# Last projection block by token tiles, with the routing of each tile beside it, and its last four weight slabs in small buffers

### What does this kernel compute?

```python
proj = rmsnorm(x, norm_mix_gain) @ w_in            # 1024 x 3072, six blocks of 512 columns
...
x = x + jnp.concatenate([ret, sgu], axis=-1) @ w_out   # 1024 x 1024, two blocks of 512 columns
h = rmsnorm(x, norm_ffn_gain)
group_logits = h @ w_rg + b_rg                     # 4 groups
gsel = one_hot(argmax(group_logits))
exp_logits = einsum('td,gde->tge', h, w_re) + b_re # 8 experts of each group
sel_logits = sum(exp_logits * gsel[:, :, None], axis=1)
top_v, top_i = top_k(sel_logits, 2)
...
y += (silu(h @ w_gate_up[g, e]) * (h @ w_up[g, e]) * gates) @ w_down[g, e]
out = rmsnorm(x + y, final_norm_gain)
```

### What was edited?

The last block (steps 56 to 63) is done one token tile after the other, all eight slabs for each, in 32 turns. The high and low parts of all eight slabs therefore lie in memory at once: the low parts of slabs 56 to 59 are made in place over their raw slabs, those of 60 to 63 over raw slabs in four small buffers that are idle then (the place of `spread_to`, `gain_row` in two halves, and `onehot`), and the high parts of 60 to 63 go where low parts lay. Transposes and logits of the tiles stand between the turns, the picks of tiles 0 and 1 are made during them, the weights of slots 1 to 3 are issued after the last raw slab, and the load of `gain_row` moves from the start of the program to the end of the dense stage.

```diff
+LATE = NSTEP - ND
+END = LATE + NT * ND
...
+        raw_lo = place("raw_lo", [P, RAW, R], F32R, arena)
+        late_at = [spread_at, gain_row_at, gain_row_at + 2 * KiB, onehot_at]
+        late_raw = [place(f"late_raw{i}", [P, R], F32, late_at[i]) for i in range(RAW)]
+        late_lo = [place(f"late_lo{i}", [P, R], F32R, late_at[i]) for i in range(RAW)]
...
-        beside += [(58 + t, ("xT", t, 0)) for t in range(NT)]
-        beside += [(NSTEP - 1, ("logits", t, 0)) for t in range(2)]
-        beside += [(NSTEP, ("xT", t, 1)) for t in range(2)]
-        beside += [(NSTEP, ("logits", 0, 1)), (NSTEP, ("xT", 2, 1)), (NSTEP, ("logits", 1, 1)),
-                   (NSTEP, ("xT", 3, 1))]
-        beside += [(NSTEP, ("logits", t, half)) for t in (2, 3) for half in range(2)]
-        beside += [(NSTEP, ("ranks",))]
+        beside += [(LATE + 4 + 2 * t, ("xT", t, 0)) for t in range(NT)]
+        beside += [(LATE + 9, ("logits", 0, 0)), (LATE + 11, ("xT", 0, 1)),
+                   (LATE + 13, ("logits", 1, 0)), (LATE + 15, ("logits", 0, 1)),
+                   (LATE + 18, ("xT", 1, 1)), (LATE + 20, ("logits", 2, 0)),
+                   (LATE + 22, ("logits", 1, 1)), (LATE + 26, ("xT", 2, 1)),
+                   (LATE + 28, ("logits", 3, 0)), (LATE + 29, ("logits", 2, 1)),
+                   (END, ("xT", 3, 1)), (END, ("logits", 3, 1)), (END, ("ranks",))]
...
+        def raw_user(g):
+            if g >= LATE + RAW:
+                return None
+            return None if g < ND else g - ND if g < ND + RAW else g - RAW
         def slot_user(g):
-            return None if g < ND else g - ND if g < ND + RAW else g - RAW
+            return g - ND if g >= LATE + RAW else g - RAW if g >= LATE else raw_user(g)
         def w_raw_of(g):
+            if g >= LATE + RAW:
+                return late_raw[g - LATE - RAW][:]
             return first_raw[:, g - RAW, :] if RAW <= g < ND else w_raw[:, g % RAW, :]
         def w_hi_of(g):
+            if g >= LATE + RAW:
+                return w_lo[:, g % RAW, :]
             return first_hi[:, g - RAW, :] if RAW <= g < ND else w_hi[:, g % RAW, :]
         def w_lo_of(g):
+            if g >= LATE:
+                return late_lo[g - LATE - RAW][:] if g >= LATE + RAW else raw_lo[:, g % RAW, :]
             return first_lo[:, g - RAW, :] if RAW <= g < ND else w_lo[:, g % RAW, :]
         def wait_raw(eng, g):
             if RAW <= g < ND:
                 eng.wait_ge(s_first[g - RAW], 16)
+            elif g >= LATE + RAW:
+                eng.wait_ge(s_late[g % RAW], 16)
             else:
                 eng.wait_ge(s_raw[g % RAW], 16 * (1 if g < RAW else g // RAW))
         def raw_loaded(g):
+            if g >= LATE + RAW:
+                return s_late[g % RAW]
...
-                if slot_user(g) is not None:
-                    sp.wait_ge(s_whi, slot_user(g) + 1)
-                    sp.wait_ge(s_wlo, slot_user(g) + 1)
+                if raw_user(g) is not None:
+                    sp.wait_ge(s_whi, raw_user(g) + 1)
+                    sp.wait_ge(s_wlo, raw_user(g) + 1)
...
-                if g == 57:
-                    aux.wait_read(sp, ("mT", NT - 2, 0))
-                    aux.wait_read(sp, ("mT", NT - 1, 0))
-                    gate(1, 1, s_wgu[0])
-                if g == 58:
-                    up(1, 1, s_wgu[0])
-                if g == 59:
-                    down(1, 1, s_wd[0])
-                if g == 60:
-                    gate(2, 2, s_wgu[1])
-                if g == 61:
-                    up(2, 2, s_wgu[1])
-            down(2, 2, s_wd[1])
-            gate_up(3, 3, s_wgu[1])
-            down(3, 3, s_wd[1])
+            aux.wait_read(sp, ("mT", NT - 2, 0))
+            aux.wait_read(sp, ("mT", NT - 1, 0))
+            for slot in (1, 2, 3):
+                gate_up(slot, slot, s_wgu[slot // 2])
+                down(slot, slot, s_wd[slot // 2])
             main.wait_full(sp, (NB - 1, NT - 1))
             gate_up(4, 4, s_wgu[2])
...
-                if g == 61:
-                    act.wait_ge(s_cleared, 16 * 2 * ND)
-                    for t in range(NT):
-                        main.wait_read(act, (NB - 2, t))
-                        half_squares(t, 0)
-                    act.activation(root_loaded[:], eps, ACT.Sqrt)
-                if g in (62, 63):
-                    read_aux(("xT", g - 62, 0), xT[:, half_rows(0), tokens(g - 62)])
-            for t in (2, 3):
+            act.activation(root_loaded[:], eps, ACT.Sqrt)
+            act.wait_ge(s_cleared, 16 * 2 * ND)
+            for t in range(NT):
+                main.wait_read(act, (NB - 2, t))
+                half_squares(t, 0)
                 read_aux(("xT", t, 0), xT[:, half_rows(0), tokens(t)])
             act.wait_ge(s_hbias, 1)
             for t in range(NT):
                 main.wait_read(act, (NB - 1, t))
+                if t == NT - 1:
+                    main.wait_full(act, (NB - 1, NT - 1))
                 half_squares(t, 1)
                 read_aux(("xT", t, 1), xT[:, half_rows(1), tokens(t)])
                 act.wait_ge(s_hss, NT + t + 1)
                 deviation(1, slice(t, t + 1), half_ss[:, 1, t:t + 1], half_ss[:, 2, t:t + 1])
-            act.wait_ge(s_rstd, 1)
-            main.wait_full(act, (NB - 1, NT - 1))
             for t in range(NT):
+                act.wait_ge(s_rstd, t + 1)
                 act.activation(hx[:, t, :], x[:, t, :], ACT.Copy, scale=stat[:, 5, t:t + 1]
...
-            pool.dma_start(gain_row[:], A["final_norm_gain"].partition_broadcast(P)).then_inc(s_gain, 16)
...
             main.wait_full(pool, (NB - 1, NT - 1))
+            pool.dma_start(gain_row[:], A["final_norm_gain"].partition_broadcast(P)).then_inc(s_gain, 16)
             own(pool.memset(xs[0][:], 0.0))
...
+            def residual(c, t):
+                item = (NB_IN + c, t)
+                main.wait_full(dve, item)
+                part = x[:, t, c * R:(c + 1) * R]
+                dve.tensor_tensor(part, main.bank(item)[:, :], part, ALU.add
+                                  ).then_inc(main.done(item), 1)
...
-                if g == 59:
-                    residual(0)
+            for t in range(NT):
+                residual(0, t)
             dve.wait_ge(s_hss, NT)
             dve.tensor_scalar(half_ss[:, 2], half_ss[:, 0], 1.0 / D, EPS, ALU.mult, ALU.add
                               ).then_inc(s_hbias, 1)
-            residual(1)
...
+            def route(t):
                 main.wait_full(dve, ("logits", t))
+                dve.wait_ge(s_rstd, t + 1)
                 own(dve.scalar_tensor_tensor(logit[:, t, 0:NE + G],
                                              main.bank(("logits", t))[:, 0:NE + G], rstd_of(1, t),
                                              brt[:], ALU.mult, ALU.add))
-            own.settle()
-            glog, elog = logit[:, :, NE:], logit[:, :, 0:NE].rearrange("p t (g e) -> p t g e", g=G)
+                own.settle()
+                own(dve.max(gtop[:, t, :], glog[:, t, :]))
...
+                dve.tensor_tensor(picked[:, t], pairs[:, t, 0], pairs[:, t, 1], ALU.add
+                                  ).then_inc(s_pick, 1)
             for t in range(NT):
-                own(dve.max(gtop[:, t, :], glog[:, t, :]))
-            own.settle()
-            for t in range(NT):
-                own(dve.max_index(gidx[:, t, :], gtop[:, t, :], glog[:, t, :]))
-            own.settle()
-            own(dve.tensor_tensor(gsel[:], along(const[:, C_I32:C_I32 + G], NT),
-                                  spread(gidx[:, :, 0], G), ALU.is_equal))
-            own.settle()
-            own(dve.tensor_tensor(emul[:], elog, spread(gsel[:], EPG), ALU.mult))
-            own.settle()
-            own(dve.tensor_reduce(slog[:], emul[:].rearrange("p t g e -> p t e g"), AX, ALU.add))
-            own.settle()
-            for t in range(NT):
-                own(dve.max(etop[:, t, :], slog[:, t, :]))
-            own.settle()
-            for t in range(NT):
-                own(dve.max_index(eidx[:, t, :], etop[:, t, :], slog[:, t, :]))
-            own.settle()
-            own(dve.scalar_tensor_tensor(eid[:], spread(gidx[:, :, 0], TOPK), float(EPG),
-                                         eidx[:, :, 0:TOPK], ALU.mult, ALU.add))
-            own.settle()
-            own(dve.tensor_tensor(pairs[:].rearrange("p t k e -> p (t k) e"),
-                                  along(const[:, C_I32:C_I32 + NE], NT * TOPK),
-                                  spread(eid[:].rearrange("p t k -> p (t k)"), NE), ALU.is_equal))
-            own.settle()
-            dve.tensor_tensor(picked[:], pairs[:, :, 0], pairs[:, :, 1], ALU.add
-                              ).then_inc(s_pick, 1)
+                residual(1, t)
+                if 0 < t < NT - 1:
+                    route(t - 1)
+                if t == NT - 1:
+                    route(NT - 2)
+                rstd(1, slice(t, t + 1), 1 + t + 1).then_inc(s_rstd, 1)
+            route(NT - 1)
...
```

(58 more changed lines are left out.)

### What did one profiled run look like?

The page is one execution under the profiler, slowest core; times in us unless marked ns, Lnnn a source line. Parts: engine busy times, 40 slices in busy tenths (PEclk is TensorE's granted clock), DMA queues, the critical chain, the costliest instruction groups (busy, mean ns, idle before and its releaser), DMA issues.

```text
span 519.5 us, 6524 instructions
## 1 busy us (share of the span) xinstructions
PE 451.1 (87%) x2246; PEld 284.2 (55%) x2246; DVE 237.9 (46%) x617; ACT 143.7 (28%) x244; POOL 81.8 (16%) x82
## 2 busy tenths in 40 slices
PE   4899999999999699992789999999999998787821
PEld 3688888888888588892333334433433433233320
DVE  3736838347845744127243245336434622011196
ACT  3464336344262532654001110111111010111014
POOL 1403535002500300011111020110110011100000
PEclk9899999999999899995579999999999999899975
DMA  8523398622122139954779999999999999997624
GB/s 312 176 67 98 101 375 266 204 89 62 62 81 81 40 112 399 380 219 187 285 303 375 413 422 417 417 419 419 419 417 420 421 419 420 417 419 291 237 95 162
DMA packets 33402, 141.80 MB, mean 273 GB/s; under 512 B 5809, under 2 KB 6081, under 8 KB 21088
## 3 DMA queue, kind: packets, MB, share of 16 engines
q1 hardware_dynamic: 28224, 132.13, 64.5%
q0 software_dynamic: 4720, 9.14, 5.1%
q10 hardware_dynamic: 432, 0.19, 0.1%
HBM read 134.04 MB, written 14.68 MB: 286 GB/s over the span
## 4 chain that ended last, share of the span: by engine, by line
PE 74%; SPq 8%; DVE 8%; DMA 7%; issue 2%; ACT 1%; DVEq 0%; POOLq 0%; ACTq 0%
PE ps_bank L1713 17%; PE ps_bank L1662 11%; PE ps_bank L1664 11%; PE ps_bank L1663 11%; PE ps_bank L1741 8%; DMA sb_wgu<-in_w_expert_up 5%; SPq L637 3%; PE ps_bank L1724 3%; PE ps_bank L1546 3%; PE ps_bank L1706 3%; SPq L644 2%; SPq L634 2%; PE ps_bank L1557 2%; PE ps_bank L1628 2%; DVE sb_x L1456 1%
## 5 line engine op out<-in xcount | busy, mean ns | idle before, releaser
L1713 PE MATMUL ps_bank<-sb_wgu,sb_xsT 128*64 128x512 f32 x512 | 123.4, 622 | 10.0 <-DMA sb_wgu<-in_w_expert_up 9.1
L1713 PEld LDWEIGHTS ps_bank<-sb_wgu,sb_xsT 128*64 128x64 f32 x512 | 38.7, 142 | 77.2 <-issue 76.9
L1662 PE MATMUL ps_bank<-sb_w_hi,sb_hT_hi 128*128 128x512 f32 x176 | 71.7, 407 | 2.2 <-DVE sb_w_lo L1072 2.2
L1664 PE MATMUL ps_bank<-sb_w_hi,sb_hT_lo 128*128 128x512 f32 x176 | 69.7, 396 | 0.0
L1663 PE MATMUL ps_bank<-sb_w_lo,sb_hT_hi 128*128 128x512 f32 x176 | 69.6, 396 | 0.0
L1741 PE MATMUL ps_bank<-sb_wd,sb_actT 128*64 128x512 f32 x256 | 60.3, 613 | 9.0 <-DVE sb_actT L1417 5.1
L1072 DVE SCALAR_TENSOR_TENSOR sb_w_lo<-sb_w_raw,sb_gmix,sb_w_hi 128x512 fp32r<-128x512 f32 x44 | 38.2, 887 | 50.8 <-ACT sb_w_hi L770 50.7
L1411 DVE TENSOR_TENSOR sb_acts<-sb_silu_g,ps_bank 128x256 f32<-128x256 f32 x16 | 6.7, 421 | 117.4 <-ACT sb_silu_g L883 117.4
L770 ACT ACTIVATE sb_w_hi<-sb_w_raw,sb_gmix 128x512 fp32r<-128x512 f32 x44 | 31.4, 721 | 64.4 <-PE ps_bank L1664 38.5
L883 ACT ACTIVATE sb_silu_g<-ps_bank 128x256 f32<-128x256 f32 x16 | 6.2, 385 | 143.0 <-PE ps_bank L1713 143.0
L1007 POOL DMA_INDIRECT sb_xs<-hx_rows,sb_row_of x16 | 16.3, 1018 | 160.3 <-DVE sb_row_of L1347 141.8
(11 more groups left out here) (194 smaller groups left out, 584.8 us busy)
## 6 DMA issues: line engine op xcount, KB each, us to landing
sb_wgu<-in_w_expert_gate_up SPq DMA_DIRECT2D x32, 1024.0 KB, 16.1
sb_wgu<-in_w_expert_up SPq DMA_DIRECT2D x32, 1024.0 KB, 18.9
sb_wd<-in_w_expert_down SPq DMA_DIRECT2D x32, 1024.0 KB, 21.3
sb_w_raw<-in_w_in SPq DMA_DIRECT2D x44, 256.0 KB, 3.1
y_rows<-sb_wide SPq DMA_DIRECT2D x16, 256.0 KB, 4.1
sb_w_raw<-in_w_out SPq DMA_DIRECT2D x16, 256.0 KB, 2.7
sb_y_in<-y_rows SPq DMA_DIRECT2D x8, 512.0 KB, 7.2
sb_x<-in_x SPq DMA_DIRECT2D x4, 512.0 KB, 6.0
```

The lines of the kernel that those rows point to most:

```text
L1662: pe.matmul(dst, high[:, k, tokens(t)], w_hi_of(g), start=first, stop=False)
L1664: ins = pe.matmul(dst, low[:, k, tokens(t)], w_hi_of(g), start=False, stop=last)
L1713: ins = pe.matmul(gate_up_bank[half, :], xsT[:, k, half], wgu[slot][:, :, k, :], start=(k == 0), stop=(k == ND - 1))
```

### What were the times without the change?

| | us |
|---|---|
| median of three runs | 517.98 |
| the profiled execution's own time | 521.34 |
| its span | 519.5 |
| TensorE busy | 451.1 |
| VectorE busy | 237.9 |
| ScalarE busy | 143.7 |
| GpSimd busy | 81.8 |
| first gather issued, after the span's start | 245.21 |
| first expert matmul (L1713) starts | 252.53 |

### Did it help?

Run time went up by 1.3%.

The changed kernel takes 526.4 us (median of four runs, 523.43 to 528.23), the kernel before in the same series 518.32 us. The ratio is 1.0131, 95% interval 1.0085 to 1.0177: slower by 4.4 to 9.2 us.

The account below looks back on a forecast made before the run. TensorE's gapless dense stage and then routing were taken to run in series before the first gather, on which the 420 GB/s expert stage hangs; the gather, waiting for stores, comes 4.8 us later. Sum: 518.0 + 4.5 = 522.5 us, range 516.5 to 526.

Parts of the forecast that it names:

- The expert stage moves as a whole with the first gather: Expert stage: streams weights at about 420 GB/s, so it shifts as a whole with the first gather.
- The router's work does not fit beside the dense stage, it lengthens it, by 8 us: TensorE, dense stage: seven logit halves (6.5 us) and three transposes (0.4 to 0.6 us each) move its end about 8 us.
- A stall of 1.5 us at the first transpose: TensorE, last block: first transpose, after its fifth step, waits for a residual from VectorE, an estimated 1.5 us.
- The dense end 9.5 us later: End of TensorE's dense stage: comes 9.5 us after the old end at 225.3 us.
- The routing tail nearly breaks even: Dense end to gather: 5.7 us to the picks, 5.0 more to the gather, D + 20.2 against D + 19.9.
- The gather waits for the stores, the stores for the weights: DMA before the first gather: stores done at D + 24.5 to 25, gather at about 250 us, 4.8 us later.
- The sum: Whole kernel: 518.0 + 4.5 = 522.5 us.
- The clock gives nothing: TensorE's clock around the gather's wait: stays low over the same wait, so it was given no time.
- The strongest way to the other side: Before the gather: no stall, stores land as routing ends, gather at D + 18.7, kernel 516.5 us or less; faster 0.17.

### Why was the prediction right, and where a size was off?

The prediction was slower by 4.5 us, 522.5 us, with a range up to 526. The direction and the mechanism hold; the size was too small: the ratio of 1.0131 (1.0085 to 1.0177) to the kernel before in the same series is 6.8 us. The median, 526.4 us, lies 0.4 us above the range, while 517.98 us times the ratio gives 524.8, inside it.

The main cause of the measured outcome: the router's logits and transposes were put in front of the end of a dense stage in which TensorE has no idle time (busy for 25.00 of the 25.00 us from 200 to 225 us before), so that end moved by 9.1 us; and the 3 MB of slot 4's weights, which wait for it, moved with it. The stores of the scaled rows queue behind those weights, and the first gather, on which the expert stage hangs, waits for the stores. In the changed kernel GpSimd stands 7.36 us before the gather, released by the stores; in the kernel before it was the row numbers that released it. With nothing changed in the old kernel but those weights issued 7.4 us later, the gather was issued 4.7 us later and the kernel took 523.04 us instead of 518.17 (ratio 1.0104, interval 1.0057 to 1.0151). With the router's work put back behind the dense end and the rest of the change kept, it took 520.97 against 519.36 us (1.0032).

Taking the wait for the stores away does not take the price away. With the stores issued ahead of those weights the changed kernel took 524.27 us (ratio 1.009, 1.0055 to 1.0126): the gather was no longer held up, but took 7.29 us beside the weights instead of 4.44. With the weights issued only behind the gather it took 525.24 us (1.0118, 1.0076 to 1.0159). Both intervals overlap that of the changed kernel. In both the gather still goes out 2.2 us later than before, with the row numbers; the rest of their price fits the 3 MB that start late, which the gather meets in the one and the expert stage has to move in the other.

Step by step:

- *The expert stage moves as a whole with the first gather.* It did in the changed kernel: the gather was issued 7.6 us later and the first refill of a weight slot 7.9. As a rule it fails: with the weights behind the gather, the gather was issued 2.2 us later than before and the kernel took 3.9 to 8.2 us more.
- *The router's work does not fit beside the dense stage, it lengthens it, by 8 us.* Right. The block took 9.1 us more; 1.5 us of them stay when the router's work is taken out, which leaves 7.6.
- *A stall of 1.5 us at the first transpose, whose residual is not ready when its turn comes.* It is there, somewhat shorter: TensorE is idle 1.19 us, for VectorE, which does the last low parts and then the residual. The terms that the prediction names for it, five preparations of 0.7 us and 0.68 us against 3.4, make only 0.8; the 1.5 was an estimate above them. With the router's work put back the stall is still 1.20 us, most of the 1.5 us that stay.
- *The dense end 9.5 us later.* It came 9.1 us later.
- *The routing tail nearly breaks even: picks 5.7 us after the dense end, and row numbers in time for a gather 0.3 us later than before.* TensorE took up the picks at 239.78 us, 6.2 us after the dense end (its last matmul starts at 233.36), but the row numbers came 2.2 us later than before and not 0.3: the step from the picks to the row numbers took 5.8 us (239.6 to 245.4) instead of 4.0 (240.0 to 244.0). ScalarE is still scaling rows until 240.2, and only then loads its table for the exponentials of the gates (1.28 us), which before was done while VectorE was picking; VectorE waits 2.07 us for them instead of 0.30. This is read from the rows; no run changed ScalarE's order. These 2.2 us are there with the stores out of the way, too: with them issued ahead of the weights, the gather still started 2.2 us later than before. The prediction had carried over the old distance from picks to gather, 5.0 us.
- *The gather waits for the stores, the stores for the weights, done 24.5 to 25 us after the old dense end, gather 4.8 us later.* The mechanism is right, and this is the term that was mis-sized. From the issue of slot 4's weights to the last store the changed kernel needs 17.2 us (233.8 to 251.0). The prediction took 14.5 from a row of DMA rates in slices of 3.1 us, which put the end at 239.8; by the issue of the last store, at 236.8, and the 3.8 to 4.7 us that stores took to land, it was at about 241, so about 15.5 us. The gain row adds 0.9 (with its load moved behind the third gather, the run took 16.3 us), of which the prediction had allowed 0.5 to 1. For the remaining 0.8 us no run was made; between 239 and 243 us the rate falls to 320 to 369 GB/s, which by an estimate from these rates and 420 GB/s may be up to 0.7 us of it, and why it falls there is open. The prediction also put nothing between the last store and the gather, which took 1.0 us (250.99 to 251.96). The gather came 6.75 us later in the profile, and 7.6 counted from the end of the block before.
- *The sum.* The prediction finds the gather 4.8 us later and adds 4.5, with no term for the 0.3. Its case to the other side has the gather 1.2 us earlier, which makes 516.8 us and not 516.5.
- *The clock gives nothing.* Right: the granted clock is 0.50 (1.2 of 2.4 GHz) from 240 to 250 us in both kernels, and the first 32 expert matmuls took 9.40 us before and 9.81 after. Before, TensorE had been doing the router's transposes and 36-column matmuls from 225 us on, and stood idle from 235.7; the clock was 0.67 on average from 230 to 240. After, with dense matmuls until 233.8, it was 0.87. The later fall bought nothing, since the gather's wait takes it down again.

The rows behind the last point, windows of the kernels before and after (stretch, then busy time of TensorE, its weight loads, VectorE, ScalarE and GpSimd, then granted clock, DMA share, GB/s):

```profile
230.00:240.00 10.00, 5.68 (x42) 5.54 (x41) 4.74 (x36) 7.81 (x13) 0.00 (x0) 0.67 0.98 400
240.00:250.00 10.00, 1.66 (x35) 1.42 (x36) 5.71 (x34) 1.59 (x3) 4.52 (x9) 0.50 0.19 51
```
```profile
230.00:240.00 10.00, 5.67 (x45) 4.64 (x45) 5.22 (x30) 5.44 (x8) 2.42 (x3) 0.87 0.53 187
240.00:250.00 10.00, 1.17 (x32) 0.90 (x28) 5.27 (x31) 3.09 (x5) 1.38 (x6) 0.50 1.00 386
```

The last two columns show the trade in one view. Before, the DMA engines moved 400 GB/s from 230 to 240 us and 51 after that, ahead of the gather; after, they move 187 and then 386, under the wait of the gather.

The strongest way to the other side, that the stores land as early as the routing ends because three rows of tiles are scaled sooner, did not come: ScalarE scales all four only after the last tile's squares, from 236.0 us on. The diff already has them in that order in its queue.

What stays open: with the router put back the kernel took 0.7 to 2.7 us more than before by the interval, and only 0.3 of it is seen at the first refill; and the 0.8 us of the longer run of transfers has no experiment of its own. That the gain row's 0.5 MB is paid back in the expert stage when it is moved there fits its time but was only argued.

### What carries over to other kernels?

Moving work "beside" a stage in which an engine is busy without gaps does not hide it; it moves the end of that stage and everything that waits for that end, transfers above all. Before such a move, list what is issued at the old end, follow each transfer to whoever waits for it, and look whether the DMA idle time it used to fill is still there. Where a stage runs at the full DMA rate, bytes moved in an idle stretch ahead of it are worth a part of their time: moving slot 4's 3 MB out of that stretch and into the stage made the way from the first refill to the end 1.7 to 3.8 us longer. A short urgent transfer is held up by a large one in front of it and by one beside it, but to reorder them gains little when the bytes of the large one are needed too: here neither order won back more than about 2 us.

### What was not expected of the hardware?

- A gather of 128 rows of 4 KB, issued by GpSimd, lands in 4.3 to 4.5 us with no weights in flight, and took 7.29 us beside 3 MB of weight loads that SyncE had issued from 6 us before it. With the same order in the old kernel, where the weights went out 8.2 us before it, it took 4.6 us. The Trainium skill, page "DMA: Bandwidth & Descriptors", section "Issuing engines are not separate DMA queues", says that transfers run on the same 16 DMA engines and interleave whichever engine starts them; the trace agrees, with 7.29 against 4.44 us: issuing from another engine was no way past the weights here.
- Four stores of 512 KB each land 2.7 to 4.6 us after their issue with no weights ahead of them and 10.2 to 10.8 us after it behind 3 MB of weights that were issued up to 3.4 us earlier.
- Moving 3 MB from the idle stretch into the stage that runs at 420 GB/s cost 1.7 to 3.8 us there (259.2 us from first refill to end, against 255.4 to 257.5, one profiled execution of each kernel), and not the 7.5 that 3.15 MB take at that rate; part of them still found idle time ahead of the refill, where the rate before had fallen to 16 GB/s.
